# A hybrid decoder layer on one core: the sample rows' mixers moved from the first up stage to the second and third

### Which function is being tuned?

```python
def conformer_conv(z, buf, conv_w, conv_b, ln_g, ln_b):
    p, gate = jnp.split(z, 2, axis=-1)
    g = p * jax.nn.sigmoid(gate)
    c, new_buf = causal_depthwise_conv(g, buf, conv_w)      # 31 taps
    c = c + conv_b
    c = layer_norm(c.reshape(bn, t, N_SUB, SUB_DIM), ...)   # per head of 64
    return jax.nn.silu(c).reshape(bn, t, GROUP_WIDTH), new_buf

def decoder_layer(x, ...):
    h = rms_norm(x, g_mix_pre)
    z = h @ w_in
    y_a, nb_pool = pool_mixer(z[..., :gw], ...)
    y_b, nb_conv = conformer_conv(z[..., gw:3 * gw], ...)
    y_c, v_rows = chunk_spatial_gating(z[..., 3 * gw:5 * gw], ...)
    y_d, nb_short = short_gated_conv(z[..., 5 * gw:], ...)
    o = jnp.concatenate([y_a, y_b, y_c, y_d], axis=-1) @ w_out
    x = x + rms_norm(o, g_mix_post)
    f = rms_norm(x, g_ffn_pre)
    f = jnp.square(jax.nn.relu(f @ w_up)) @ w_down          # 1024 -> 4096 -> 1024
    x = x + rms_norm(f, g_ffn_post)
```

### Which lines change?

The sample's gating and pooling go to the end of U(0, 0) and to the first panel of U(0, 1) on TensorE; its window sums go into W(0, 0) on VectorE. The 31 taps go into U(0, 1) (taps 0 to 3, 4 to 11, 12 to 19 after panels 0, 1, 2) and U(0, 2) (taps 20 to 30 after panel 0). Centring, squares, roots, and the normalise-and-swish steps go into U(0, 2), after panels 1 and 2. The sums of batch 0's seven products lie in other memory (`x_in` and the third tile of `f2_sb` in place of memory that the sample's tensors hold), so the copies of W(0, 0) have fewer waits, and `w_result` has one wait for the sample's stores. The seven additions of `w_result` are as many as before. `halves`, which sets the width of the up panels, is not in the diff.

```diff
         def w_sum(b):
             if b == 0:
-                return [x5, x6, c12, c11, c21, c22, x4]
+                x7, x8, x9 = (x.rearrange("p (h c) -> p h c", h=2) for x in (x_in[:, 0, :], x_in[:, 1, :], f2_sb[:, 2, :]))
+                return [x5, x6, x7, x8, c11, c12, x9]
...
-                        if i >= 4:
-                            act.wait_ge(smp_conv, 2 * TAPS)
-                        if i == NS7 - 1:
-                            act.wait_ge(smp_st, 48 + 16 * p)
+                        if (p, i) == (1, NS7 - 1):
+                            act.wait_ge(smp_d, 4)
...
# ScalarE, w_panel (second panel of W): the sample's steps taken out
-                    if first:
-                        sample_conv_square()
                     w_copy(j, 4)
                     split_hi(j + 1)
                     w_copy(j, 5)
-                    if first:
-                        sample_conv_root()
-                        sample_swish()
-                        split_hi(j + 2)
-                        w_copy(j, 6)
-                    else:
-                        w_copy(j, 6)
-                        split_hi(j + 2)
+                    w_copy(j, 6)
+                    split_hi(j + 2)
...
# ScalarE, after u_panel(b, q, p)
-                        if b == 0 and q == 0:
-                            if p == 0:
-                                sample_pool_out()
+                        if (b, q, p) == (0, 1, 0):
+                            sample_pool_out()
+                        if (b, q, p) == (0, 2, 1):
+                            sample_conv_square()
+                        if (b, q, p) == (0, 2, 2):
+                            sample_conv_root()
+                            sample_swish()
...
# VectorE, w_result
                 if b == 0:
-                    add(c22, m1, m6, 0)
...
+                    dve.wait_ge(smp_st, 64)
+                    add(c12, m1, m6, 0)
...
# VectorE, w_panel, first W panel
-                    if first:
-                        sample_taps(range(20, 26))
+                    if order[j][1:3] == (0, 0):
+                        sample_windows()
...
-                    if first:
-                        sample_taps(range(26, TAPS))
...
# VectorE, w_panel, second W panel
-                    if first:
-                        sample_centre()
...
-                    if first:
-                        sample_conv_out()
...
# VectorE, u_panel, between sums_1 and sums_2
-                    elif p == NP - 2 and (b, q) == (0, 0):
-                        sample_taps(range(9, 20))
-                    elif p == NP - 2 and q == 0:
+                    elif p == NP - 2 and q == 0 and b > 0:
                         y_tile(b - 1, p)
...
-            sample_windows()
...
# VectorE, after u_panel(b, q, p)
-                        if b == 0 and q == 0:
+                        if (b, q) == (0, 1):
                             if p == 0:
                                 sample_gate()
                                 sample_short()
-                                sample_taps(range(0, 3))
+                            if p < 3:
+                                sample_taps((range(0, 4), range(4, 12), range(12, 20))[p])
+                        if (b, q) == (0, 2):
+                            if p == 0:
+                                sample_taps(range(20, TAPS))
                             if p == 1:
-                                sample_taps(range(3, 9))
+                                sample_centre()
+                            if p == 2:
+                                sample_conv_out()
...
# TensorE
-                    if (b, q, p, i) == (0, 0, 1, 1):
-                        sample_mean()
-                    if (b, q, p, i) == (0, 0, 1, 4):
-                        sample_var()
...
-                if kind == "U" and b == 0 and q == 0:
-                    if p == 0:
-                        sample_gating()
-                        sample_pool()
+                if (kind, b, q, p) == ("U", 0, 0, 3):
+                    sample_gating()
+                if (kind, b, q, p) == ("U", 0, 1, 0):
+                    sample_pool()
+                if (kind, b, q, p) == ("U", 0, 2, 1):
+                    sample_mean()
+                if (kind, b, q, p) == ("U", 0, 2, 2):
+                    sample_var()
```

More of the change, by code:

```diff
@@ L1215, in w_panel @@
             def w_panel(j):
-                first = order[j][1:3] == (0, 0)
                 if order[j][3] == 0:
@@ L1918, in w_result @@
                 if b == 0:
-                    add(c22, m1, m6, 0)
[L1920 to L1924, removed]
+                    dve.wait_ge(smp_st, 64)
+                    add(c12, m1, m6, 0)
+                    add(m7, c12, m7, 1)
+                    add(c21, m7, m4, 2)
+                    add(c22, m7, m5, 3)
+                    add(c12, c12, m5, 2)
+                    add(c12, c12, m3, 5)
                     add(c11, m1, m2, 6)
```

### Where does the old version spend its time?

The page is one execution under the profiler, slowest core; times in us unless marked ns, Lnnn a source line. Parts: engine busy times, 40 slices in busy tenths (PEclk is TensorE's granted clock), DMA queues, the critical chain, the costliest instruction groups (busy, mean ns, idle before and its releaser), DMA issues.

```text
span 2129.6 us, 33048 instructions
## 1 busy us (share of the span) xinstructions
PE 2047.3 (96%) x13769; PEld 1862.0 (87%) x13769; DVE 1358.4 (64%) x1976; ACT 917.1 (43%) x1520; POOL 107.6 (5%) x190
## 2 busy tenths in 40 slices
PE   6999999997999999999999999999999999999998
PEld 5877777787798898989899898889898999999998
DVE  3786878688677685568577646758674564344344
ACT  4423232225565543456545345554533442423142
POOL 3010101010000000000000000000000000000000
PEclk9999999999899999999999999999999999999999
DMA  7844646464232334344242535342234333223221
GB/s 254 297 181 166 229 169 227 168 225 141 72 113 86 120 101 149 123 153 134 95 127 72 159 124 168 134 130 91 82 124 142 121 107 131 80 82 98 80 81 61
DMA packets 185417, 287.43 MB, mean 135 GB/s; under 512 B 6543, under 2 KB 162868, under 8 KB 177060
## 3 DMA queue, kind: packets, MB, share of 16 engines
q1 hardware_dynamic: 161444, 169.99, 25.0%
q0 software_dynamic: 22784, 114.28, 15.3%
q10 hardware_dynamic: 1040, 1.05, 0.1%
HBM read 245.01 MB, written 40.57 MB: 134 GB/s over the span
## 4 chain that ended last, share of the span: by engine, by line
PE 84%; DVE 7%; ACT 3%; DMA 2%; issue 2%; POOL 0%; ACTq 0%; POOLq 0%; DVEq 0%
PE mm L2310 21%; PE mm L2308 21%; PE mm L2309 21%; PE mm L2605 5%; PE mm L2606 5%; PE mm L2607 5%; DVE w_lo L1407 2%; ACT w_hi L849 2%; DMA mixc<-mixT_scratch 1%; DVE conv L1488 1%; PE mm L2317 1%; PE mm L2316 1%; PE tr L2323 1%; DMA raw<-in_w_in 1%; PE tr L2546 1%
## 5 line engine op out<-in xcount | busy, mean ns | idle before, releaser
L2308 PE MATMUL mm<-act_hi,w_hi 128*128 128x512 f32 (+2 forms) x1728 | 630.5, 365 | 8.1 <-DVE act_lo L1477 5.3
L2310 PE MATMUL mm<-act_hi,w_lo 128*128 128x512 f32 (+2 forms) x1728 | 630.4, 365 | 0.0
L2309 PE MATMUL mm<-act_lo,w_hi 128*128 128x512 f32 (+2 forms) x1728 | 624.5, 361 | 0.0
L1407 DVE TENSOR_TENSOR w_lo<-raw,w_hi 128x2048 fp32r<-128x2048 f32 x116 | 265.8, 2292 | 350.6 <-ACT w_hi L849 350.6
L2308 PEld LDWEIGHTS mm<-act_hi,w_hi 128*128 128x128 f32 x1728 | 326.4, 189 | 60.1 <-issue 12.2
L2309 PEld LDWEIGHTS mm<-act_lo,w_hi 128*128 128x128 f32 x1728 | 326.5, 189 | 57.0 <-issue 2.4
L2310 PEld LDWEIGHTS mm<-act_hi,w_lo 128*128 128x128 f32 x1728 | 326.3, 189 | 50.6
L849 ACT ACTIVATE w_hi<-raw 128x2048 fp32r<-128x2048 f32 x116 | 221.8, 1912 | 276.3 <-PE mm L2310 143.3
L2308 PE MATMUL mm<-w_hi,u_hi 128*128 128x256 f32 x896 | 248.8, 278 | 0.5 <-DVE u_lo L1841 0.2
L2310 PE MATMUL mm<-w_hi,u_lo 128*128 128x256 f32 x896 | 247.4, 276 | 0.0
L2309 PE MATMUL mm<-w_lo,u_hi 128*128 128x256 f32 x896 | 247.4, 276 | 0.0
(11 more groups left out here) (303 smaller groups left out, 3399.5 us busy)
## 6 DMA issues: line engine op xcount, KB each, us to landing
raw<-in_w_ffn_up SPq DMA_DIRECT2D x64, 1024.0 KB, 5.3
raw<-in_w_ffn_down SPq DMA_DIRECT2D x72, 512.0 KB, 4.1
raw<-in_w_ffn_down SPq DMA_DIRECT2D x28, 1024.0 KB, 5.1
w_hi<-whi_scratch POOLq DMA_DIRECT2D x24, 1024.0 KB, 5.2
w_lo<-wlo_scratch POOLq DMA_DIRECT2D x24, 1024.0 KB, 7.9
raw<-in_w_out SPq DMA_DIRECT2D x16, 1024.0 KB, 5.5
whi_scratch<-w_hi POOLq DMA_DIRECT2D x8, 1024.0 KB, 8.7
wlo_scratch<-w_lo POOLq DMA_DIRECT2D x8, 1024.0 KB, 11.1
```

The lines of the kernel that those rows point to most:

```text
L1407: DVE.tensor_tensor(w_lo[:, s, :, :], raw[:, r // 2, :, :], w_hi[:, s, :, :].bitcast(fp32), ALU.subtract)\
L2308: PE.matmul(out, whi, xhi, start=(k == 0), stop=False)
L2309: PE.matmul(out, whi, xlo, start=False, stop=False)
L2310: return PE.matmul(out, wlo, xhi, start=False, stop=(k == K - 1))
```

### What were the times without the change?

| | |
|---|---|
| median of 3 runs | 2131.41 us (2130.89 to 2133.67) |
| the profiled execution's own time | 2131.37 us |
| its span in the profile | 2129.6 us |
| TensorE matmul busy | 2047.3 us, 96% |
| VectorE busy | 1358.4 us, 64% |
| ScalarE busy | 917.1 us, 43% |
| mean granted TensorE clock | 0.989 |
| chain that ended last | TensorE 84%, VectorE 7%, ScalarE 3%, DMA 2%, issue 2% |

### Faster or slower?

New time over old: 1.0025, so close to no change.

The changed kernel took 2137.44 us (median of 11 runs, 2133.63 to 2142.59), the kernel before 2131.41 us (11 runs beside it). The ratio is 1.0025 with a 95% interval of 1.0017 to 1.0034: about 5 us slower (3.6 to 7.2 us by the interval; the medians lie 6.0 us apart).

The account below looks back on a forecast made before the run. TensorE was taken to bound this part: 2131.4 us, less 0.4 for the old wait, plus 1.3 for the taps and 3.4 for roots and swish, gives 2135.7 us, range 2132.2 to 2139.0.

Parts of the forecast that it names:

- The main cause: Third up stage: ScalarE's roots and swish, with two table loads, run ahead of the fourth panel's squares; loss about 3.4 us.
- Its size in waits: Third-to-fourth panel turn, third up stage: squares some 6 us late; TensorE loses 2.4 us, then 1 us more.
- The convolution's taps in the second up stage: VectorE: 16 taps (2.6 us) ahead of the fourth panel's sums, 0.7 us to spare, 1.9 us late; loss about 1.3 us.
- The gain: First three up and down stages of batch 0: the old placement's one TensorE wait, 0.4 us, is won.
- The product sums' new memory: Follow-up runs' theory B: the product sums' new memory costs the time, ratio 1.0025; no chance given.

### Why was the prediction right?

Here an up stage makes, in four panels, the squared activations that the down stage behind it multiplies; ScalarE and VectorE prepare these operands and do the sample's mixer steps in the same queues, and TensorE waits when an operand is late.

The changed kernel is 1.0025 times as slow as the kernel before (1.0017 to 1.0034), near 5 us. The prediction added up 2131.4 - 0.4 + 1.3 + 3.4 = 2135.7 us; 2137.44 was measured, and in a second set of runs 2135.12 beside 2131.25 before (ratio 1.0017, 1.0007 to 1.0026). That it is slower is clear in both; whether by more than 0.2%, to which the prediction gave a chance of 0.50, is not.

*The main cause* was named: in the third up stage ScalarE does the sample's square roots and swish ahead of the fourth panel's squares, so the operands of the down stage come late, and TensorE waits 2.0 us for the first product's and 0.9 us for the second's. Shown from both sides: with that step alone moved to the end of the down stage the changed kernel took 2131.92 us, ratio 0.9999 (0.9989 to 1.0008), and both waits were gone; with that step alone moved late, the product sums in their new memory and all other mixer steps left where they were, the kernel took 2136.13 us, ratio 1.0022 (1.0013 to 1.0031), with a new wait of 2.3 us.

*Its size in waits* was about right. The prediction had the squares some 6 us late, with ScalarE and VectorE waiting for each other between the roots and the swish, and TensorE waiting 2.4 us for the first product and 1 us for the second. Measured against ScalarE's cast ahead of them, the squares were 5.5 us late; the waits were 2.0 and 0.9 us.

*The convolution's taps in the second up stage*, on VectorE ahead of the fourth panel's sums: 1.3 us predicted, 0.4 and 1.0 us measured as two waits. The prediction counted them against the 0.7 us that VectorE had to spare ahead of the second product's sums; the first product's operand came late too. Putting those taps elsewhere removed both waits and brought the second down stage back to 38.10 us, but won no time that can be measured (ratio 1.0021, 1.0012 to 1.0029): in its profile the first down stage got 1.9 us longer, with a new wait behind the moved taps.

*The gain*: 0.4 us predicted for the wait that the old placement caused; it went, as forecast, and was worth 0.65 us with the restart behind it.

*The term that was missing* is the pace of TensorE's matmuls behind a wait. The prediction counted each wait once and let the later matmuls run at their old pace. The waits alone come to 3.9 us where the prediction had 4.3: 4.25 us in the four new ones and 0.3 us for the restarts behind them, less 0.65 us for the old one. In both profiles of the change the second down stage then ran with its matmuls 0.1178 us apart in place of 0.1133, which is 1.4 us. Together this is the 5.3 us that the first six stages lost (257.30 against 252.04 us). So part of the closeness is luck: the waits were put a little too high, and a term of 1.4 us that the sum did not have came on top. Why that pace holds stays open; in the profile with the roots and the swish moved it was absent, though that stage runs ahead of them, so not all of what that kernel won back is shown to come from the move.

*The product sums' new memory*, the rival cause, is out: moved alone, the ratio was 0.9995 (0.9986 to 1.0005).

### What carries over to other kernels?

A side job in an engine's queue costs what it delays. The same roots and swish cost about 5 us at the panel turn, where the next operands are made just in time, and nothing that can be measured at the end of the down stage, though there too ScalarE and VectorE waited for each other (1.1 and 2.0 us): so look for the place by the lead that the operands have, and not by an engine's busy share. A down stage is no safe place as such: the window sums and four taps together in the first one made a new wait of 0.5 us. Be most careful with a step that passes back and forth between two in-order queues; at the panel turn each waited for the other's backlog (1.6 and 2.0 us), and both held their own main work meanwhile. A new wait on the bounding engine can cost more than its length: with the step moved late alone, 2.3 us of wait came with a loss of 4.2 us over the two stages there (the clock fell behind it); in the changed kernel 2.9 us of wait came with 3.1 us.

### What did the runs show of the hardware?

- Behind some short waits the matmuls run at a second pace with the granted clock at 1.00: 128x256 matmuls 0.1178 us apart in place of 0.1133, for a few products or a whole stage (172 against 179 in 20 us). The same two waits (0.4 and 1.0 us) had it behind them in both profiles of the change and not in that of the kernel with the roots and the swish moved; with the product sums alone moved, three products ran at it with no wait listed ahead of them in that stretch, only a gap of 0.17 us between two starts. What starts, holds or ends it stays open.
- A wait of 1.84 us was followed by the 1.2 GHz level in one profile (granted clock 0.50 from 761 to 763 us) and by an unchanged clock in both profiles of the change (1.00); one of 2.31 us was followed by 0.52. Near 1640 us every profile has a gap of 2.7 to 3.2 us between two matmul starts; the granted clock from 1640 to 1655 us was below 1.00 in five of eight, with a gap of 2.7 us in one of these, and 1.00 in three, with a gap of 3.0 us in one. So the length of the gap alone did not decide it.
